# The first modulations of a decoder layer in four chunks of 256 features, with the first two inner tiles accumulated feature tile by feature tile

## The chip, the cores and the metric

The program runs on the 8 cores of one Trainium2 chip, all with the same instructions and each on its own tokens. A core has TensorE (PE, matmul), VectorE (DVE), ScalarE (ACT), GpSimd (POOL) and SyncE (SP, which only issues DMAs here); each engine works through its instructions in order and waits on semaphores. The metric is the device time of the slowest core in microseconds, lower is better.

## What is computed

One layer of a post-LN decoder block with adaptive modulation. `c` is a conditioning row, one for the prompt and one for the core's sample token:

```
mod = (silu(c) @ w_ada + b_ada).reshape(9, 1024)
h = x * (1 + mod[1]) + mod[0]
x = layer_norm(ALPHA * x + 0.5 * mod[2] * swiglu(h, ffn1_wg, ffn1_wu, ffn1_wd))
h = x * (1 + mod[4]) + mod[3]
x = layer_norm(ALPHA * x + mod[5] * mixer(h))          # windowed attention, two head groups
h = x * (1 + mod[7]) + mod[6]
x = layer_norm(ALPHA * x + 0.5 * mod[8] * swiglu(h, ffn2_wg, ffn2_wu, ffn2_wd))
swiglu(h) = (silu(h @ wg) * (h @ wu)) @ wd              # 1024 -> 2816 -> 1024
```

Each core handles 704 token columns (its own 128 prompt tokens, one sample token at column 128, and the keys that its attention needs). The change is in the first two lines only: mod[0], mod[1], the first `h`, and the first two of the 22 inner tiles of the first SwiGLU.

## The kernel before

Activations lie transposed: 8 feature tiles k of 128 features on the partitions, 704 token columns in two halves g of 352. To keep float32 accuracy, every operand is split into a high part (`hi`, rounded by ACT) and a low part (`lo`, the rest, subtracted by POOL or DVE), and each product is three matmuls (`mm3`, lines 463 to 465): hi by hi, hi by lo, lo by hi.

The start has these steps. Bias lines: PE multiplies one-hot columns (`HOT`, two DMAs of 970.7 KB together) in 15 pieces of up to 512 columns, DVE copies them back, and SP later writes them to DRAM (`lines_a`, `lines_b`). First modulations: `w_ada_first`, 1024 rows by 2048 columns (mod[0] and mod[1]), comes as eight DMAs of 1 MB into `ADA4`, one per feature tile k of `c`, in pieces of 8 KB per partition; PE accumulates the eight in bank 7 (line 1392, four matmuls per k side by side), DVE copies the result (`modrow`, line 1239), PE transposes it (line 1400), DVE adds the bias (`modT`, line 1244) and sets the scale `A9` (line 491) and shift `B9`. Then the input: for each half g and tile k DVE writes `HF` = A9 * Y + B9 (lines 554, 558), ACT writes the high part of `H` (line 575), POOL the low part (line 580).

Unit u = 2f + g is inner tile f for half g: gate and up products, 8 k by 2 by 3 = 48 matmuls, in banks 0 and 1 or 2 and 3 by turns (`up_pe`, line 587). The first two units (f = 0) go feature tile by feature tile as `H` comes; all others have `H` complete. After a unit, ACT takes the SiLU of the gate (`SIL`, line 630), DVE multiplies (`GF`, line 649), ACT and POOL split (`G`, lines 638, 643). Two inner tiles make a chunk c, and `FFN1_STEPS` gives the order on all engines: up of chunk 0, up of chunk 1, down of chunk 0 (96 matmuls in 16 groups, banks 4 to 7), up of chunk 2, down of chunk 1, and so on to chunk 10. DVE adds each down result to `Y` (line 659); the fifth group of a down step needs the bank that the first one's addition frees.

Beside this, DVE computes the other seven modulations itself: 56 tiles of `w_ada_t` (512 KB each, three buffers `ADAT`) are multiplied with the conditioning rows `CB` (lines 515, 518: two rows, prompt and sample), two tiles after each of three of a chunk's four `GF`. SP's DMAs are in one queue in program order, and the weights of a later tile stand behind an ADAT DMA that waits for a tile to be used (`ada_used`): the weight pieces are numbered q, wg and wu of inner tiles 0 to 3 being q = 0 to 7, wd of tiles 0 and 1 q = 8, 9; four raw buffers (`RAW`) and six split buffers (`Whi`, `Wlo`). A piece is rounded by ACT (line 447) and subtracted by POOL or DVE (line 454).

Of the kernel before, what the change touches and what calls it, by code (L numbers as in the profile page):

```python
# [215 lines left out]
def build(nc, io):  # L216
    ctx = ExitStack()
    with ctx:
# [310 lines left out]
        def full_by_act(stage, k):  # L529

            return stage == 1 and k % 2 == 1

        def input_dve(dve, stage, g):
            n = stage
            if stage:
                dve.wait_ge(ln_std, g + 1)
                dve.reciprocal(RSTD[g][:, :], RSTD[g][:, :]).then_inc(ln_rstd, 1)
                dve.wait_ge(ln_rstd, g + 1)
                scale_tile_dve(dve, g, 0)
            for k in range(KT):  # L540
                if stage == 0 and k % 2 == 0:
                    dve.wait_ge(x_in[k // 2], 16)
                if stage:
                    if k + 1 < KT:
                        scale_tile_dve(dve, g, k + 1)
                    dve.wait_ge(h_scaled, KT * g + k + 1)
                    if full_by_act(stage, k):
                        if g == 0:
                            dve.tensor_scalar(HF[g][:, k, P:P + 1], Y[:, k, P:P + 1], A9[n][:, k, 1:2], B9[n][:, k, 1:2],
                                              ALU.mult, ALU.add).then_inc(h_sample, 1)  # L550
                        continue
                ranges = [(0, P), (P + 1, TG)] if g == 0 else [(0, TG)]
# [1055 lines left out]
```

## Time and profile before

| | us |
|---|---|
| median of 3 runs | 1024.45 (1023.02 to 1024.52) |
| span of the profiled execution, slowest core | 1021.3 |
| spans of all eight cores | 1014.7 to 1021.3 |
| PE busy in that span | 920.0 (90%) |
| DVE busy | 586.6 (57%) |
| POOL busy | 387.8 (38%) |
| ACT busy | 287.1 (28%) |

The span runs from the first to the last instruction of the slowest core (core 1). For the profiled execution no device time is given beside the span; the median of the runs is 3.15 us above it. PE is the engine to look at: from about 50 us to the end of the first SwiGLU it is close to fully busy, so an idle stretch of PE at the start is not made up later. All times below are from the start of the span.

### The profile page before, as it was taken

The page shows a single profiled execution, that of the slowest core. Times are in us where ns is not written, and L with a number is a line of the kernel's source. Part 1 is how long each engine was busy: PE and PEld are TensorE (multiplying, and loading weights), DVE is VectorE, ACT ScalarE, POOL GpSimd, SP SyncE. Part 2 cuts the span into 40 slices and gives each one's busy share as a digit, 9 for nine tenths or more (in the row PEclk, how much of TensorE's full clock was granted, in tenths as well). Part 3 has the DMA queues.
Part 4 walks back from the last instruction along what each step waited for, and adds up shares of the span by engine and source line. Part 5 has one row for each costly group of instructions (what it writes and reads, how often), then busy time and mean ns, then how long its engine had stood idle before and what let it go on. Part 6 is the DMA issues. An engine that isn't in the chain of part 4 may idle for free.

```text
span 1021.3 us, 13881 instructions; the slowest of 8 cores (1014.7 to 1021.3 us)
## 1 busy us (share of the span) xinstructions
PE 920.0 (90%) x5568; PEld 850.8 (83%) x5568; DVE 586.6 (57%) x909; ACT 287.1 (28%) x432; POOL 387.8 (38%) x222
## 2 busy tenths in 40 slices
PE   5689999999999999999997977999999968887892
PEld 1279999999999999999997757997675868877892
DVE  2487948586685858572417588200212377777672
ACT  3142212212222212222122154210421234545541
POOL 0276525445444535444433255320110042455540
PEclk9599999999999999999998977999755678999896
DMA  8947638464463735344421215910360253776602
GB/s 251 322 150 244 186 109 225 135 214 148 154 191 111 222 120 195 111 130 80 127 63 41 65 35 120 220 42 1 129 147 25 64 177 117 228 221 204 207 1 21
DMA packets 57884, 141.73 MB, mean 139 GB/s; under 512 B 23029, under 2 KB 26885, under 8 KB 56070
## 3 DMA queue, kind: packets, MB, share of 16 engines
q1 hardware_dynamic: 57820, 140.84, 46.3%
q8 instruction: 44, 0.72, 0.3%
q14 instruction: 20, 0.16, 0.0%
HBM read 139.40 MB, written 8.69 MB: 145 GB/s over the span
## 4 chain that ended last, share of the span: by engine, by line
PE 70%; DVE 13%; ACT 6%; issue 5%; DMA 3%; SPq 2%; ACTq 0%; POOL 0%; DVEq 0%
PE psum L463 16%; PE psum L465 16%; PE psum L464 16%; PE psum L469 5%; ACT Whi L447 4%; PE psum L853 3%; DMA Y<-in_x_t 2%; DVE GF L1361 2%; DVE HF L554 2%; PE psum L786 2%; PE psum L470 2%; PE psum L686 2%; PE psum L821 1%; DVE JUNK L515 1%; DVE Y L527 1%
## 5 line engine op out<-in xcount | busy, mean ns | idle before, releaser
L454 POOL TENSOR_TENSOR Wlo<-RAW,Whi 128x1024 fp32r<-128x1024 f32 (+1 forms) x93 | 242.6, 2627 | 294.4 <-ACT Whi L447 294.4
L463 PE MATMUL psum<-H,Whi 128*128 128x352 f32 x784 | 254.3, 324 | 10.1 <-POOL H L580 5.8
L465 PE MATMUL psum<-H,Wlo 128*128 128x352 f32 x784 | 253.4, 323 | 0.0
L464 PE MATMUL psum<-H,Whi 128*128 128x352 f32 x784 | 253.3, 323 | 0.0
L447 ACT ACTIVATE Whi<-RAW 128x1024 fp32r<-128x1024 f32 x110 | 111.1, 1045 | 190.8 <-PE psum L465 119.8
L463 PEld LDWEIGHTS psum<-H,Whi 128*128 128x128 f32 x784 | 148.3, 189 | 12.1 <-issue 5.6
L469 PE MATMUL psum<-H,Whi 128*128 128x260 f32 x480 | 125.1, 357 | 27.7 <-DVE GU L1355 13.9
L464 PEld LDWEIGHTS psum<-H,Whi 128*128 128x128 f32 x784 | 148.3, 189 | 0.0
L465 PEld LDWEIGHTS psum<-H,Wlo 128*128 128x128 f32 x784 | 148.2, 189 | 0.0
L469 PEld LDWEIGHTS psum<-H,Whi 128*128 128x128 f32 x480 | 97.1, 202 | 31.8 <-DVE GU L1355 15.8
L463 PE MATMUL psum<-G,Whi 128*128 128x352 f32 x352 | 115.3, 328 | 8.3 <-DVE Y L659 8.3
L659 DVE SCALAR_TENSOR_TENSOR Y<-psum,G,Y 128x352 f32<-128x352 f32 x176 | 101.4, 580 | 34.5 <-PE psum L465 34.5
L643 POOL TENSOR_TENSOR G<-GF,G 128x352 fp32r<-128x352 f32 x44 | 53.2, 1209 | 172.9 <-ACT G L638 172.9
L465 PE MATMUL psum<-G,Wlo 128*128 128x352 f32 x352 | 114.6, 325 | 0.0
L464 PE MATMUL psum<-G,Whi 128*128 128x352 f32 x352 | 114.6, 325 | 0.0
L470 PE MATMUL psum<-H,Wlo 128*128 128x130 f32 x480 | 111.1, 232 | 0.0
L518 DVE CUSTOM_DVE_ANT_0 JUNK<-ADAT,CB 128x1024 f32<-128x1024 f32 x56 | 105.6, 1886 | 1.9
L470 PEld LDWEIGHTS psum<-H,Wlo 128*128 128x128 f32 x480 | 98.7, 206 | 0.1
L649 DVE TENSOR_TENSOR GF<-SIL,psum 128x352 f32<-128x352 f32 x44 | 22.8, 518 | 123.1 <-ACT SIL L630 123.1
L515 DVE CUSTOM_DVE_ANT_0 JUNK<-ADAT,CB 128x1024 f32<-128x1024 f32 x56 | 87.7, 1565 | 4.0
L463 PEld LDWEIGHTS psum<-G,Whi 128*128 128x128 f32 x352 | 67.3, 191 | 9.0 <-DVE Y L659 8.9
L630 ACT ACTIVATE SIL<-psum 128x352 f32<-128x352 f32 x44 | 20.4, 463 | 184.4 <-PE psum L465 184.4
(201 smaller groups left out, 1257.9 us busy)
## 6 DMA issues: line engine op xcount, KB each, us to landing
ADAT<-in_w_ada_t SPq DMA_DIRECT2D x56, 512.0 KB, 5.7
RAW<-in_ffn_wg SPq DMA_DIRECT2D x29, 512.0 KB, 4.7
RAW<-in_ffn_wu SPq DMA_DIRECT2D x29, 512.0 KB, 6.8
RAW<-in_ffn_wd SPq DMA_DIRECT2D x25, 512.0 KB, 6.0
ADA<-in_w_ada_first SPq DMA_DIRECT2D x8, 1024.0 KB, 21.1
RAWG<-in_ffn_wg SPq DMA_DIRECT2D x9, 512.0 KB, 5.0
RAWH<-in_ffn_wu SPq DMA_DIRECT2D x9, 512.0 KB, 4.7
rows_a<-lines_a SPq DMA_DIRECT2D x32, 138.8 KB, 6.0
```

Source lines behind the costliest of these rows:

```text
L447: act.activation(Whi[q % RINGS][:, 0:n], RAW[r][:, 0:n], ACT.Copy).then_inc(w_hi, 1)
L454: eng.tensor_tensor(Wlo[q % RINGS][:, 0:n], RAW[raw_slot(q)][:, 0:n], Whi[q % RINGS][:, 0:n].bitcast(F32), ALU.subtract).then_inc(split_by ...
L463: pe.matmul(out, whi, xhi, start=first, stop=False)
L464: pe.matmul(out, whi, xlo, start=False, stop=False)
L465: return pe.matmul(out, wlo, xhi, start=False, stop=last)
L469: pe.matmul(out[:, 0:2 * NQ], whi, x, start=first, stop=False)
L470: return pe.matmul(out[:, 0:NQ], wlo, x[:, 0, :], start=False, stop=last)
L515: dve.tensor_tensor_reduce(JUNK[:, :], ADAT[i % 3][:, :], CB[:, 0, :], 1.0, 0.0, ALU.mult, ALU.add, modT[:, t, 0:1]).then_inc(ada_junk, 1)
L518: dve.tensor_tensor_reduce(JUNK[:, :], ADAT[i % 3][:, :], CB[:, 1, :], 1.0, 0.0, ALU.mult, ALU.add, modT[:, t, 1:2]).then_inc(ada_used, 1)
L643: pool.tensor_tensor(G[c % 2][:, j, 1, group(g)], GF[u % 2][:, :], G[c % 2][:, j, 0, group(g)].bitcast(F32), ALU.subtract).then_inc(g_lo, 1)
L659: dve.scalar_tensor_tensor(Y[:, d, group(g)], b[:, 0:TG], G9[0][:, d, 0:1], Y[:, d, group(g)], ALU.mult, ALU.add).then_inc(y_evac, 1)
L853: last = pe.matmul(out, PT[u % 3][rows, i, :], V[rows, i, cols], start=(i == 0), stop=(i == blocks - 1))
```

## The change

The columns of mod[0] and mod[1] are taken in four chunks i of 256 features each, that is two feature tiles, k = 2i and 2i + 1. A chunk is two DMAs of 1 MB (128 partitions by 8 pieces of 256 columns, 1 KB a piece); `ADAC` 0 and 3 lie in the space of `ADAT` and half of `CB`, so `CB` and the first `ADAT` tiles are loaded after the last chunk is used. Per chunk PE makes eight matmuls (`ada4_pe`), DVE copies, PE transposes (`ada4_turn_pe`), DVE reduces, adds the bias twice and sets the scale (`ada4_mod_dve`). Weights and input tiles stand between the chunks in SP's queue. The first input is made for all 704 columns of a feature tile at a time, in two buffers `HF0`. Units 0 to 3 (inner tiles 0 and 1, both halves) are accumulated together over k in all eight banks, except the up product of unit 3, which waits for bank 7 until the last chunk is read (`last_up_pe`).

```diff
-            for k in range(KT):
-                sp.dma_start(ADA4[:, k, :], io["w_ada_first"][:, k, :]).then_inc(ada4_in[k], 16)
             sp.dma_start(vecT[:, :], io["vec_t"]).then_inc(rows_in, 16)
             sp.dma_start(xS[:, :, :], io["xs_t"]).then_inc(xs_in, 16)
-            for q in range(2):
-                fetch(sp, q)
             for i in range(4):
+                if i == 3:
+                    sp.wait_ge(ada4_done, 1)
+                for s in range(2):
+                    m = slice(D * s + 256 * i, D * s + 256 * i + 256)
+                    sp.dma_start(ADAC[i][:, :, 256 * s:256 * s + 256], io["w_ada_first"][:, :, m]).then_inc(ada4_in[i], 16)
+                if i < 2:
+                    fetch(sp, 2 * i)
+                    fetch(sp, 2 * i + 1)
                 sp.dma_start(Y[:, 2 * i:2 * i + 2, :], io["x_t"][:, 2 * i:2 * i + 2, :]).then_inc(x_in[i], 16)
...
             sp.dma_start(lines_b, HOT[0:NH, WIDE_A:]).then_inc(lines_out, 16)
+            sp.wait_ge(ada4_done, 4)
+            sp.dma_start(CB[:, :, :].rearrange("p n k -> p (n k)"), bass.AP(io["c_rows"].tensor, 0, [[0, P], [1, 2 * D]])).then_inc(cb_in, 16)
...
+        def ada4_pe(pe, i):
+            pe.wait_ge(ada4_in[i], 32)
+            need(pe, ada4_taken, i)
+            for r in range(2):
+                for j in range(4):
+                    last = pe.matmul(bank[7][32 * j:32 * j + 32, :], siluT[:, 4 * r + j, :], ADAC[i][:, 4 * r + j, :],
+                                     start=(r == 0), stop=(r == 1))
+            last.then_inc(ada4_done, 1)
...
+        def first_input_dve(dve, k):
+            if k % 2 == 0:
+                dve.wait_ge(x_in[k // 2], 16)
+            need(dve, h_lo, k - 1)
...
+        def first_up_pe(pe, k, units):
+            for u in units:
+                f, g = u // 2, u % 2
+                for which, name in enumerate(("ffn1_wg", "ffn1_wu")):
+                    if (u, which) == (3, 1):
+                        continue
...
+            for k in range(KT):
+                pe.wait_ge(h_lo, k + 1)
+                if k % 2 == 0:
+                    first_up_pe(pe, k, range(4))
+                    if k + 2 < KT:
+                        ada4_pe(pe, k // 2 + 1)
+                else:
+                    first_up_pe(pe, k, range(2))
+                    if k + 1 < KT:
+                        ada4_turn_pe(pe, k // 2 + 1)
+                    first_up_pe(pe, k, range(2, 4))
+            last_up_pe(pe)
...
+                need(pe, gf_done, u - 3 if c == 1 and j == 0 else u - 1)
```

What moves on PE, first before: the last modulation matmuls, the transposes, and then the first unit, whose 96 matmuls with the second follow without any other work between (waits in brackets: `ada4_in7` the eighth DMA, `ada4_evac` DVE's copy, `h_lo` POOL's low part of `H`).

```order
L1392 MATMUL psum<-ADA_55,siluT 32x512 [waits ada4_in7]
L1392 MATMUL psum<-ADA_55,siluT 32x512 x3
L1400 MATMUL psum<-ident,modrow 128x128 [waits ada4_evac,const_ready]
L1400 MATMUL psum<-ident,modrow 128x128 x3
L463 MATMUL psum<-H,Whi_56 128x352 [waits w_lo_dve,h_lo,w_lo_pool,line_evac]
L464 MATMUL psum<-H,Whi_56 128x352
L465 MATMUL psum<-H,Wlo_62 128x352
...
L463 MATMUL psum<-H,Whi_56 128x352 [waits h_lo]
```

And PE after: the end of feature tile 0 for four units, then chunk 1's modulation matmuls, feature tile 1 for units 0 and 1, the transposes, and feature tile 1 for units 2 and 3.

```order
L470 MATMUL psum<-H,Whi_63 128x352 [waits w_lo_dve]
L471 MATMUL psum<-H,Whi_63 128x352
L472 MATMUL psum<-H,Wlo_69 128x352
L531 MATMUL psum<-ADAC_58,siluT 32x512 [waits ada4_taken,ada4_in1]
L531 MATMUL psum<-ADAC_58,siluT 32x512 x7
L470 MATMUL psum<-H,Whi_61 128x352 [waits w_lo_pool,h_lo]
...
L472 MATMUL psum<-H,Wlo_68 128x352
L538 MATMUL psum<-ident,modrow 128x128 [waits ada4_evac]
L538 MATMUL psum<-ident,modrow 128x128 x3
```

The modulation work of chunks 1 to 3 now stands inside the stream of the first four units, and the matmuls that a chunk makes possible stand behind it.

ACT before, from the first weight pieces (`Whi` from `RAW`) to the first SiLU (`SIL`):

```order
L447 ACTIVATE Whi_57<-RAW_69 128x1024 [waits raw_in1]
L575 ACTIVATE H<-HF_53 128x352 [waits h_full] x8
L575 ACTIVATE H<-HF_54 128x352 [waits h_full] x8
L447 ACTIVATE Whi_58<-RAW_70 128x1024 [waits raw_in2]
L447 ACTIVATE Whi_59<-RAW_71 128x1024 [waits raw_in3]
L1148 ACTIVATE CB<-CB 128x2048 [waits cb_in]
L447 ACTIVATE Whi_60<-RAW_68 128x1024 [waits raw_in0]
L447 ACTIVATE Whi_61<-RAW_69 128x1024 [waits raw_in1]
L630 ACTIVATE SIL_84<-psum 128x352 [waits lines_out,up_done]
```

ACT after:

```order
L454 ACTIVATE Whi_62<-RAW_74 128x1024 [waits raw_in1]
L454 ACTIVATE Whi_63<-RAW_75 128x1024 [waits raw_in2]
L454 ACTIVATE Whi_64<-RAW_76 128x1024 [waits raw_in3]
L569 ACTIVATE H<-HF_55 128x704 [waits h_full]
L569 ACTIVATE H<-HF_56 128x704 [waits h_full]
...
L454 ACTIVATE Whi_65<-RAW_73 128x1024 [waits raw_in0,ada4_done]
L454 ACTIVATE Whi_66<-RAW_74 128x1024 [waits raw_in1]
L1223 ACTIVATE CB<-CB 128x2048 [waits cb_in]
L698 ACTIVATE SIL_89<-psum 128x352 [waits lines_out,up_done]
```

Pieces 2 and 3 moved ahead of the first rounding of `H`, and `CB` moved behind pieces 4 and 5.

## Rows read from the trace of the kernel before

**Rows 1.** Busy time of each engine by stretch; then granted clock, DMA share, GB/s:

```profile
65.60:69.75 4.15, 0.00 (x1) 0.00 (x1) 1.48 (x3) 3.44 (x4) 1.92 (x1) 1.00 0.00 0
69.75:86.97 17.22, 17.11 (x96) 16.82 (x97) 14.27 (x19) 3.85 (x7) 11.31 (x6) 0.90 0.62 166
86.97:121.60 34.63, 34.63 (x216) 34.37 (x216) 30.97 (x35) 8.36 (x14) 21.30 (x10) 1.00 0.72 225
121.60:123.80 2.20, 0.04 (x2) 0.00 (x1) 2.13 (x9) 1.00 (x2) 0.43 (x1) 1.00 0.52 196
123.80:137.40 13.60, 13.60 (x76) 13.60 (x77) 8.50 (x22) 1.62 (x3) 5.23 (x3) 0.87 0.48 150
150.00:197.00 47.00, 47.00 (x297) 47.00 (x297) 33.09 (x55) 9.65 (x14) 21.00 (x10) 1.00 0.59 169
```

**Rows 2.** Timeline, VectorE and TensorE, 69 to 124 us: start, length, what, [idle before, releaser]:

```profile
69.18 0.52 DVE L649 TENSOR_TENSOR GF<-SIL,psum 128x352 f32<-128x352 f32 x1 [2.67 <-ACT SIL L630]
...
71.31 3.27 DVE L518 CUSTOM_DVE_ANT_0 JUNK<-ADAT,CB 128x1024 f32<-128x1024 f32 x1
...
76.52 1.22 DVE L518 CUSTOM_DVE_ANT_0 JUNK<-ADAT,CB 128x1024 f32<-128x1024 f32 x1
...
86.39 0.52 DVE L649 TENSOR_TENSOR GF<-SIL,psum 128x352 f32<-128x352 f32 x1 [2.53 <-ACT SIL L630]
...
97.34 0.52 DVE L649 TENSOR_TENSOR GF<-SIL,psum 128x352 f32<-128x352 f32 x1 [2.81 <-ACT SIL L630]
...
122.25 0.52 DVE L649 TENSOR_TENSOR GF<-SIL,psum 128x352 f32<-128x352 f32 x1
...
123.80 0.43 PE L463 MATMUL psum<-G,Whi 128*128 128x352 f32 x1 [2.16 <-DVE Y L659]
```

**Rows 3.** Timeline, POOL and ACT, 67 to 86 us:

```profile
67.83 5.67 POOL L454 TENSOR_TENSOR Wlo<-RAW,Whi 128x1024 fp32r<-128x1024 f32 x2 [3.55 <-ACT Whi L447]
68.61 0.44 ACT L630 ACTIVATE SIL<-psum 128x352 f32<-128x352 f32 x1
...
84.95 1.06 ACT L447 ACTIVATE Whi<-RAW 128x1024 fp32r<-128x1024 f32 x1 [2.39 <-DMA RAW<-in_ffn_wu]
```

**Rows 4.** Timeline, 23 to 50 us: what waited for the opening DMAs:

```profile
23.77 1.06 PE L1392 MATMUL psum<-ADA,siluT 128*32 128x512 f32 x8
25.32 0.16 PEld L1392 LDWEIGHTS psum<-ADA,siluT 128*32 128x32 f32 x8 [0.47 <-DMA ADA<-in_w_ada_first]
...
38.06 1.93 PE L1392 MATMUL psum<-ADA,siluT 128*32 128x512 f32 x8 [0.78 <-DMA ADA<-in_w_ada_first]
...
46.41 1.64 DVE L554 TENSOR_SCALAR HF<-Y,A,B 128x128 f32<-128x128 f32 x2 [0.18 <-DMA Y<-in_x_t]
...
49.17 1.66 DVE L554 TENSOR_SCALAR HF<-Y,A,B 128x128 f32<-128x128 f32 x2 [0.19 <-DMA Y<-in_x_t]
```

**Rows 5.** DMA view of two stretches, 641 to 646 and 1011 to 1019 us: packets and sizes:

```profile
DMA packets 2357, 1.09 MB, mean 218 GB/s; under 512 B 1732, under 2 KB 2232, under 8 KB 2357
...
DMA packets 1040, 0.53 MB, mean 66 GB/s; under 512 B 16, under 2 KB 1040, under 8 KB 1040
...
q1 hardware_dynamic: 1040, 0.53, 74.9%
```

**Rows 6.** Timeline, 40 to 48 us, from the transposes to the first unit:

```profile
40.90 1.09 PE L1400 MATMUL psum<-ident,modrow 128*128 128x128 f32 x4 [0.91 <-DVE modrow L1239]
...
42.02 0.77 DVE L1244 TENSOR_TENSOR modT<-psum,vecT 128x8 f32<-128x8 f32 x4 [1.27 <-PE psum L1400]
...
44.66 0.65 DVE L554 TENSOR_SCALAR HF<-Y,A,B 128x128 f32<-128x128 f32 x2
...
45.52 0.50 ACT L575 ACTIVATE H<-HF 128x352 fp32r<-128x352 f32 x1 [2.85 <-DVE HF L558]
...
46.10 1.82 POOL L580 TENSOR_TENSOR H<-HF,H 128x352 fp32r<-128x352 f32 x2 [2.86 <-ACT H L575]
...
47.17 0.63 PE L463 MATMUL psum<-H,Whi 128*128 128x352 f32 x1 [5.19 <-POOL H L580]
```

More of the change, by code:

```diff
@@ L242, in build @@
         HF = [arena.at(f"HF{g}", [P, KT, TG], F32, at["G"] + 16 * T * (1 - g)) for g in range(2)]
-        ADA4 = arena.at("ADA4", [P, KT, 2048], F32, at["H"])
+        HF0 = [arena.at(f"HF0{i}", [P, T], F32, at["G"] + 16384 + 4 * T * i) for i in range(2)]
+        assert 16384 + 8 * T <= 32 * T and 16384 <= 3 * 4096 + 8192 and RINGS == 6
+        ADAC = [arena.at(f"ADAC{i}", [P, KT, 512], F32, o) for i, o in enumerate(
+            (at["ADAT"], at["G"], at["RING"] + 8192 * 4, at["ADAT"]))]
         Whi = [arena.at(f"Whi{i}", [P, D], F32R, at["RING"] + 8192 * i) for i in range(RINGS)]
@@ new lines, in first_input_lo @@
+        def first_input_lo(pool, k):
+            pool.wait_ge(h_hi, k + 1)
+            pool.tensor_tensor(H[:, k, 1, :], HF0[k % 2][:, :], H[:, k, 0, :].bitcast(F32), ALU.subtract).then_inc(h_lo, 1)
+        def first_up_pe(pe, k, units):
[4 more added lines that the diff above has]
+                        continue
+                    hi, lo = weights(pe, name, f)
+                    ks = slice(k * P, (k + 1) * P)
+                    last = mm3(pe, bank[2 * u + which][:, 0:TG], hi[:, ks], lo[:, ks], H[:, k, 0, group(g)], H[:, k, 1, group(g)],
+                               k == 0, k == KT - 1)
+                if k == KT - 1 and u < 3:
+                    last.then_inc(up_done, 1)
@@ L525, in scale_tile_dve, with last_up_pe, h_at @@
+        def last_up_pe(pe):
+            hi, lo = weights(pe, "ffn1_wu", 1)
+            pe.wait_ge(ada4_taken, 4)
+            for k in range(KT):
+                ks = slice(k * P, (k + 1) * P)
+                last = mm3(pe, bank[7][:, 0:TG], hi[:, ks], lo[:, ks], H[:, k, 0, group(1)], H[:, k, 1, group(1)],
+                           k == 0, k == KT - 1)
+            last.then_inc(up_done, 1)
+        def h_at(g, k):
+            return KT + KT * g + k + 1
         def scale_tile_dve(dve, g, k):
@@ L527, in scale_tile_dve @@
             dve.tensor_tensor(Y[:, k, group(g)], Y[:, k, group(g)], RSTD[g][:, :], ALU.mult).then_inc(h_scaled, 1)
[L529 to L539, printed above, removed]
-            for k in range(KT):
[L541 to L552, printed above, removed]
-                for a, b in ranges:
-                    last = dve.tensor_scalar(HF[g][:, k, a:b], Y[:, k, g * TG + a:g * TG + b], A9[n][:, k, 0:1],
-                                             B9[n][:, k, 0:1], ALU.mult, ALU.add)
@@ L611, in down_pe @@
                 pe.wait_ge(g_lo, unit(c, 1, g) + 1)
+                if c == 0:
+                    pe.wait_ge(gf_done, 4)
                 for d in range(KT):
@@ L1089, in _ @@
                 split_lo(pool, q)
-            for g in range(2):
-                input_lo(pool, 0, g)
+            for k in range(KT):
+                first_input_lo(pool, k)
             for q in range(2, RINGS):
@@ L1142, in _ @@
                 split_hi(act, q)
-            for g in range(2):
-                input_hi(act, 0, g)
-            for q in range(2, 4):
+            for k in range(KT):
+                if k == 0:
+                    for q in range(2, 4):
+                        split_hi(act, q)
+                first_input_hi(act, k)
+            act.wait_ge(ada4_done, 3)
+            for q in range(4, RINGS):
                 split_hi(act, q)
@@ L1148, in _ @@
             act.activation(CB[:, :, :], CB[:, :, :], ACT.Silu).then_inc(cb_ready, 1)
-            for q in range(4, RINGS):
-                split_hi(act, q)
             q = RINGS
```

173 lines of the change are left out of this document (101 added, 72 removed).

## The prediction, made before the changed kernel was run

> **What bounds the kernel now.** I read the busy time by stretch first [rows 1]. From 150 to 197 us, a full chunk, TensorE is busy all 47.00 us with 297 matmuls recorded, 0.158 us each at the full granted clock. A unit of 48 matmuls is then 7.6 us. So the first SwiGLU, once it runs, is bound by TensorE, and a delay of it is a delay of the end. What is left to win or lose lies before about 137 us: the start at 47.17 [rows 6], an idle stretch of 4.15 us and one of 2.20 us, and after each a stretch at a mean granted clock of 0.90 and 0.87, which costs 10% of 17.22 or 13% of 13.60, 1.7 us, per restart [rows 1].
>
> Then the timeline of VectorE [rows 2], since the second idle stretch ends with it. From the first GF at 69.18 to the eighth at 122.25 VectorE does twelve modulation tiles; the matmul of the fifth down group starts at 123.80, released by VectorE's addition to Y. I call this start D and the first GF T0: D is 54.6 us after T0. Up to there TensorE's own work is not the limit: from 86.97 to 121.60 it only reaches the fifth group earlier [rows 1]. So two chains set D: what releases the first GF, and what VectorE, with ScalarE and the weights that SP sends behind the modulation tiles, does from there. After D all is as before, so the change in D is the change in the time.
>
> **What sets T0 before.** The first unit is long done; ScalarE rounds all of H, four pieces and CB first, and the SiLU comes at 68.61 [rows 3], 0.57 before T0. After the change unit 0 is complete only with feature tile 7, so T0 hangs on the interleaved stream.
>
> **Start of that stream.** The eight modulation DMAs land 3.18 us apart, from the fourth at 25.32 to the eighth at 38.06, so their stream begins at 12.6; two input tiles take 2.76 (46.41 to 49.17), and the weight pair with two of these 8.35 (38.06 to 46.41), so a pair of weights takes 2.8 [rows 4]. In the new queue order chunk 0 lands at 12.6 + 6.4 = 19.0, weights 0 and 1 at 21.8, the input at 24.6, chunk 1 at 31.0, weights 2 and 3 at 33.8. ScalarE takes pieces 2 and 3 before it rounds the first tile, so this tile waits for weights that it did not wait for: the last split takes 1.06 [rows 3], the rounding 0.8, POOL 1.8, handovers 0.2. TensorE starts at 37.7 if pieces of 1 KB cost nothing extra. VectorE's part hides: its copies of the bias lines and the first scale are done by about 33.
>
> The price of 1 KB pieces stands in no row. Lower end: nothing, the rate of the 8 KB pieces, 0.40 us a piece and engine (3.18 us, 8 pieces on each of 16 engines) [rows 4]; a gain is left out, as the moved bytes are the same. Upper end: the store at the end, 1040 packets of about 516 B in 74.9% of 8 us, 0.092 us each, 11.8 us for a chunk's 128 pieces an engine [rows 5]. Nearer is a stretch of mostly small loads, 2357 packets in 5 us, 0.034 us each at a mean of 463 B [rows 5]. On the line from there to the 8 KB piece, 1 KB costs 0.060 us, a chunk 7.7 instead of 6.4. Two chunks stand before the start, so I add 2.6 and start TensorE at 40.3; the range keeps 0 and 10.8.
>
> The small-load row says that 1 KB is not yet free. The Trainium skill (DMA: Bandwidth & Descriptors, Specifications) says that a transfer runs at line rate from 512 B up. By it the 2.6 would be nothing and the sum below 2.6 us lower; no run here shows 1 KB loads yet.
>
> **The loop of the stream.** Per chunk, TensorE in its order does: an even feature tile for four units, 21 matmuls, 3.3 us; the next chunk's modulation, eight matmuls in two sets of 1.06, 2.1 us [rows 4]; the odd tile for units 0 and 1, 12 matmuls, 1.9 us; the transposes; then 9 matmuls, 1.4 us. Then it must wait for the even tile of the new chunk, whose scale has only now left the transposes. That hand-over is read step by step [rows 6]: transposes to VectorE 1.1 (40.90 to 42.02); four small VectorE steps at 0.19 (0.77 for four), 0.8; the input 0.86 for 352 columns (44.66 to 45.52), taken as 1.2 for 704; ScalarE 0.50 for 352 and 1.06 for 1024 [rows 3], so 0.8; POOL 0.91 for 352, so 1.8; three handovers, 0.2. In sum 5.9, of which the 1.4 of matmuls hide a quarter. The idle of about 3.5 us lies between the two that dropped the clock, so each restart gets the 1.7. A cycle is 3.3 + 1.7 + 2.1 + 1.9 + 5.9 = 14.9. The DMA needs less for it (7.7 + 2.8, with weights 2.8 more), so from the second chunk on the transfers no longer bound it.
>
> Three cycles from 40.3 end at 85.0. Tile 6 takes 5.0, unit 0 of tile 7 another 1.0: the first unit is done at 91.0, and with 0.57 for SiLU and handover **T0 is 91.5, against 69.18**. CB and the first modulation tiles, now loaded after the last chunk is read (about 77), arrive before that (3.2 and 1.6 us each), and pieces 4 and 5 and CB on ScalarE fit before 91. So they cost nothing; if chunk 3 were read after 85, they would.
>
> **From T0 to D.** The same twelve tiles in the same order. One gain: POOL's splits of pieces 4 and 5 ran beside the first tile (67.83 to 73.5) [rows 3], where a pass of VectorE took 3.27 against 1.22 alone [rows 2]; now they are nearly over at T0. That gives 2.1. The SiLU of unit 2 still waits for piece 7, which SP sends behind a modulation tile (landing before 84.95 [rows 3], GF at 86.39 [rows 2]). Units 2 and 3 are already done then, and TensorE cannot use this: unit 6 needs the fifth GF (T0 + 28, 97.34 before). So D = 91.5 + 54.6 - 2.1 = 144.0, 20.2 later than 123.80. TensorE's share after T0 (2.4 + 3.8 + 30.3 + 3.8 = 40.3) lies below the 52.5 and gains nothing.
>
> **Sum.** The profiled span of 1021.3 becomes 1041.5; the median of the runs stands 3.15 above the span, so 1044.6.
>
> **Rivals.** *The hand-over is hidden (faster).* If H came as fast as TensorE takes it, T0 would be 40.3 + 7 x 3.3 + 1.7 + 6.3 + 3.3 (transposes) + 1.6 = 76.3, and with VectorE undisturbed, twelve tiles at 2.8, eight GF at 0.45, waits of 2.53 and 2.81 and 1 for the gate, D would be T0 + 43.5 = 119.8: 1020.4. It decides when T0 plus the tail falls below 123.80. Against it is TensorE's order: the transposes stand three quarters through a cycle, and only 9 matmuls behind them. *The clock holds.* With 3.5 us idle not enough to drop it, three times 1.7 fall away: 1039.5. *Small pieces cost what the store's do.* Then 8.2 more: 1052.8; for it speaks that only the store has pieces near this size, against it that it writes DRAM. *The stream does not interleave*, that is, all runs at the end together and D stays: within 0.2% of 1024.45; only if the tail shrinks by just what T0 loses.
>
> **Numbers.** Forecast 0.62, clock holds 0.17, small pieces dear 0.13, hidden hand-over 0.05, no change 0.03. The range takes the clock case with free pieces and a shorter tail (1034) up to the dear pieces (1053). About 0.2%, 2 us, is what a measurement here can tell from no change; faster 0.05, same 0.03, slower 0.92.
>
> **What would show it.** In the new profile: the first up matmul at about 40; TensorE idle about 3.5 us ahead of feature tiles 2, 4 and 6, each time released by POOL's H; cycles of 15 us; the first GF near 91 and D near 144; after it TensorE fully busy. The prediction is wrong if the first GF comes before about 75, or if D follows it by clearly less than 50.

## The result and the profile after

| | before | after |
|---|---|---|
| median of 4 runs, us | 1024.28 (1023.02 to 1024.52) | 1051.67 (1050.54 to 1060.37) |
| ratio of the times | | 1.0294, interval 1.025 to 1.0337 |
| span of the profiled execution, us | 1021.3 | 1048.5 |
| first up matmul / first GF / start of the fifth down group, us | 47.17 / 69.18 / 123.80 | 47.60 / 97.39 / 150.08 |

The change made the kernel slower, as forecast, but by 27 us instead of 20 (forecast 1044.6, range 1034 to 1053). Three runs lie between 1050.5 and 1052.8. In the one at 1060.37 the cores of one die had a clock of 0.885 to 0.905, which the ratio includes (by the means without it 1051.29 / 1024.03 = 1.0266), while from here on executions with a die at a lower clock that lie over 1.5% above the kernel's fastest are left out.

First the busy time by stretch of the changed kernel on its slowest core, which answers to [rows 1]. The columns are the stretch, its length, busy time of PE, PEld, DVE, ACT and POOL, the granted clock, the DMA share and GB/s.

```profile
35.84:47.60 11.76, 0.04 (x1) 0.03 (x1) 7.79 (x12) 2.79 (x3) 2.03 (x1) 0.50 0.99 300
...
59.49:62.56 3.07, 0.00 (x1) 0.00 (x1) 1.37 (x5) 1.58 (x2) 1.72 (x2) 1.00 0.97 251
62.56:67.67 5.11, 5.11 (x21) 4.89 (x22) 0.00 (x0) 0.00 (x0) 1.60 (x1) 0.67 0.73 267
...
73.58:76.65 3.07, 0.01 (x1) 0.00 (x0) 1.38 (x5) 1.58 (x2) 1.72 (x2) 1.00 0.01 3
76.65:87.66 11.01, 11.01 (x62) 9.05 (x62) 1.95 (x7) 0.00 (x0) 1.59 (x1) 0.85 0.13 45
...
90.74:97.70 6.96, 6.96 (x34) 6.96 (x35) 0.31 (x1) 3.28 (x4) 6.30 (x3) 0.77 0.55 188
97.70:150.08 52.38, 41.72 (x250) 41.14 (x248) 47.32 (x62) 12.85 (x22) 27.94 (x14) 0.92 0.67 211
177.00:224.00 47.00, 47.00 (x297) 47.00 (x296) 33.15 (x55) 9.65 (x14) 21.08 (x10) 1.00 0.56 164
```

TensorE is idle for 11.76 us ahead of its first up matmul, then 3.07 us in every cycle, and each restart runs at a lower mean clock (21 matmuls in 5.11 us at 0.67). In the idle before 76.65 the DMA engines do almost nothing (share 0.01), so TensorE isn't waiting for data there. From the first GF to the fifth down group TensorE works 41.72 of 52.38 us, while VectorE works 47.32. A later full chunk (177 to 224) is as before: 47.00 us with 297 matmuls.

The timeline of TensorE and VectorE gives the releasers (start, length, what, [idle before, releaser]):

```profile
27.79 3.64 PE L531 MATMUL psum<-ADAC,siluT 128*32 128x512 f32 x16 [10.13 <-DMA ADAC<-in_w_ada_first]
...
47.60 0.63 PE L470 MATMUL psum<-H,Whi 128*128 128x352 f32 x1 [11.72 <-issue]
...
62.56 0.43 PE L470 MATMUL psum<-H,Whi 128*128 128x352 f32 x1 [3.07 <-POOL H L573]
...
76.65 0.51 PE L470 MATMUL psum<-H,Whi 128*128 128x352 f32 x1 [3.07 <-POOL H L573]
...
81.75 1.92 PE L531 MATMUL psum<-ADAC,siluT 128*32 128x512 f32 x16
83.61 0.43 PE L470 MATMUL psum<-H,Whi 128*128 128x352 f32 x1
...
85.63 0.60 PE L538 MATMUL psum<-ident,modrow 128*128 128x128 f32 x4
...
90.74 0.66 PE L470 MATMUL psum<-H,Whi 128*128 128x352 f32 x1 [3.07 <-POOL H L573]
...
97.39 0.52 DVE L717 TENSOR_TENSOR GF<-SIL,psum 128x352 f32<-128x352 f32 x1 [8.35 <-ACT SIL L698]
97.82 1.22 DVE L518 CUSTOM_DVE_ANT_0 JUNK<-ADAT,CB 128x1024 f32<-128x1024 f32 x1
...
148.53 0.52 DVE L717 TENSOR_TENSOR GF<-SIL,psum 128x352 f32<-128x352 f32 x1
...
150.08 0.66 PE L470 MATMUL psum<-G,Whi 128*128 128x352 f32 x1 [4.65 <-DVE Y L727]
```

The first chunk's modulation matmuls wait 10.13 us for the DMA. That the stream's first matmul is put down to "issue" hides the same thing: ScalarE gets weights 2 and 3 only at 42.37, and the first H is rounded behind them:

```profile
28.92 1.06 ACT L454 ACTIVATE Whi<-RAW 128x1024 fp32r<-128x1024 f32 x1 [13.19 <-DMA RAW<-in_ffn_wg]
...
42.37 1.06 ACT L454 ACTIVATE Whi<-RAW 128x1024 fp32r<-128x1024 f32 x1 [11.14 <-DMA RAW<-in_ffn_wg]
43.66 1.06 ACT L454 ACTIVATE Whi<-RAW 128x1024 fp32r<-128x1024 f32 x1 [0.24 <-DMA RAW<-in_ffn_wu]
44.62 0.77 ACT L569 ACTIVATE H<-HF 128x704 fp32r<-128x704 f32 x1
```

So three losses are to be told apart: **landing** (when the stream starts), **loop** (its cycles) and **tail** (first GF to fifth down group).

### The profile page after: what moved, and what is told of

Its sections match the earlier page's. It is cut to its first block, busy times and chain, and to the rows that moved or that the text cites. A ratio compares the mean times of both kernels' runs of the same rounds, so it can differ in the third digit from the quotient of the medians.

```text
span 1048.5 us, 13904 instructions; the slowest of 8 cores (1038.1 to 1048.5 us)
## 1 busy us (share of the span) xinstructions
PE 922.8 (88%) x5580; PEld 859.1 (82%) x5580; DVE 581.4 (55%) x914; ACT 285.3 (27%) x424; POOL 385.5 (37%) x214
## 4 chain that ended last, share of the span: by engine, by line
PE 71%; DVE 13%; issue 6%; ACT 5%; DMA 3%; POOL 1%; SPq 0%; ACTq 0%; DVEq 0%
PE psum L470 16%; PE psum L471 16%; PE psum L472 16%; PE psum L476 4%; ACT Whi L454 4%; PE psum L921 3%; DVE GF L1441 2%; DMA ADAC<-in_w_ada_first 2%; DVE JUNK L518 2%; PE psum L854 2%; PE psum L477 1%; PE psum L754 1%; PE psum L889 1%; DVE Y L604 1%; DVE YQ L1033 1%
## 5 line engine op out<-in xcount | busy, mean ns | idle before, releaser
L470 PE MATMUL psum<-H,Whi 128*128 128x352 f32 x784 | 257.3, 328 | 26.9 <-issue 11.7
L471 PE MATMUL psum<-H,Whi 128*128 128x352 f32 x784 | 255.8, 326 | 0.0
L470 PEld LDWEIGHTS psum<-H,Whi 128*128 128x128 f32 x784 | 150.6, 192 | 30.7 <-issue 14.4
L454 ACT ACTIVATE Whi<-RAW 128x1024 fp32r<-128x1024 f32 x110 | 111.3, 1046 | 195.5 <-PE psum L472 120.4
L471 PEld LDWEIGHTS psum<-H,Whi 128*128 128x128 f32 x784 | 150.4, 192 | 0.0
L470 PE MATMUL psum<-G,Whi 128*128 128x352 f32 x352 | 115.6, 328 | 10.8 <-DVE Y L727 10.8
L476 PEld LDWEIGHTS psum<-H,Whi 128*128 128x128 f32 x480 | 96.7, 202 | 32.2 <-DVE GU L1435 16.0
L472 PE MATMUL psum<-G,Wlo 128*128 128x352 f32 x352 | 114.7, 326 | 0.0
L470 PEld LDWEIGHTS psum<-G,Whi 128*128 128x128 f32 x352 | 67.5, 192 | 11.5 <-DVE Y L727 11.4
## 6 DMA issues: line engine op xcount, KB each, us to landing
ADAC<-in_w_ada_first SPq DMA_DIRECT2D x8, 1024.0 KB, 16.8
```

The source lines that it names most:

```text
L454: act.activation(Whi[q % RINGS][:, 0:n], RAW[r][:, 0:n], ACT.Copy).then_inc(w_hi, 1)
L470: pe.matmul(out, whi, xhi, start=first, stop=False)
L471: pe.matmul(out, whi, xlo, start=False, stop=False)
L472: return pe.matmul(out, wlo, xhi, start=False, stop=last)
L476: pe.matmul(out[:, 0:2 * NQ], whi, x, start=first, stop=False)
```

## The experiments

Each kernel is the changed one with one edit, except where it says otherwise; all compute the whole layer. Ratios are to the kernel before, timed beside it; it took 1021 to 1024 us in these sessions, so two kernels of different sessions are better compared by their ratios than by their times. The times in the trace are medians of the eight cores of the profiled execution, in us, with the range over the cores where it matters, since the slowest one counts. They vary from one execution to the next: e9 leaves the start as it is in the changed kernel and has the first up matmul at 45.8 instead of 47.5.

| kernel | first up matmul | first GF | first addition to Y, 0.6 ahead of the fifth down group | ratio (interval) |
|---|---|---|---|---|
| before | 47.4 | 69.4 | 123.5 | 1 |
| changed | 47.5 (41.9 to 48.5) | 97.1 | 148.9 | 1.0294 (1.025 to 1.0337) |
| e1 constants in two loads each | 44.1 (39.2 to 47.9) | 93.8 | 145.9 | 1.0244 (1.0228 to 1.0259) |
| e2 8 KB pieces | 37.9 (36.5 to 38.7) | 87.7 | 140.2 | 1.0175 (1.0158 to 1.0192) |
| e5 2 KB pieces | 42.1 (39.7 to 44.7) | 92.2 | 144.4 | 1.0242 (1.0225 to 1.0259) |
| e6 two queues | 43.7 (42.0 to 46.5) | 93.4 | 145.5 | 1.0213 (1.0191 to 1.0235) |
| e3 loop undone | | 78.9 (73.1 to 83.3) | 134.1 | 1.0085 (1.0059 to 1.0111) |
| e7 one chunk ahead | 45.1 (40.5 to 51.2) | 81.5 | 133.9 | 1.0121 (1.01 to 1.0143) |
| e9 light tail | 45.8 (39.8 to 49.8) | 95.8 | 138.1 | 1.0157 (1.0142 to 1.0172) |
| e4 before, light tail | 47.0 | 69.0 | 120.5 | 0.9987 (0.9977 to 0.9997) |
| e8 loop undone, 8 KB, light | 56.1 | 65.6 | 119.8 | 0.9971 (0.996 to 0.9982) |
| e11 ahead, 8 KB | 37.6 | 72.0 | 124.4 | 1.0023 (1.0013 to 1.0034) |
| e12 ahead, 8 KB, light | 38.0 | 71.9 | 114.7 | 0.9895 (0.9877 to 0.9913) |

### Landing: 8 KB pieces (e2)

Theory: the 1 KB pieces hold the queue up. Rival: the two loads of bias constants (`HOT`, 35 partitions) ahead of the chunks do (e1).

```diff
-                    sp.dma_start(ADAC[i][:, :, 256 * s:256 * s + 256], io["w_ada_first"][:, :, m]).then_inc(ada4_in[i], 16)
+                    ks = slice(4 * s, 4 * s + 4)
+                    sp.dma_start(ADAC[i][:, ks, :], io["w_ada_first"][:, i, ks, :]).then_inc(ada4_in[i], 16)
...
-        "w_ada_first": w_ada[:, :2 * D].reshape(KT, P, 2 * D).transpose(1, 0, 2),
+        "w_ada_first": w_ada[:, :2 * D].reshape(KT, P, 2, 4, 256).transpose(1, 3, 0, 2, 4).reshape(P, 4, KT, 512),
```

> The changed kernel with the first modulation columns laid out chunk by chunk in DRAM, so that each 1 MB load has one piece of 8 KB per partition instead of eight of 1 KB. Theory Q and rival P both say: chunk 0 at 19 to 21, first unit at 38 to 41, first GF at 88 to 91, fifth down group at 140.5 to 143.5, time 6 to 9 us below the changed kernel (about 1044). A third reading, that the late landing comes from the new order of the queue, says no change.

Measured: 1041.06 us median against 1051.67, some 10 us, more than the 6 to 9 expected; in the traces the first addition to Y comes 8.7 us earlier. Timeline of its slowest core:

```profile
19.85 3.64 PE L531 MATMUL psum<-ADAC,siluT 128*32 128x512 f32 x16 [1.77 <-DMA ADAC<-in_w_ada_first]
...
38.20 0.63 PE L470 MATMUL psum<-H,Whi 128*128 128x352 f32 x1 [7.61 <-issue]
...
52.76 0.50 PE L470 MATMUL psum<-H,Whi 128*128 128x352 f32 x1 [3.06 <-POOL H L573]
...
87.36 0.52 DVE L717 TENSOR_TENSOR GF<-SIL,psum 128x352 f32<-128x352 f32 x1 [8.24 <-ACT SIL L698]
...
139.73 0.66 PE L470 MATMUL psum<-G,Whi 128*128 128x352 f32 x1 [4.67 <-DVE Y L727]
```

Chunk 0 is used at 19.85 instead of 27.79, the stream starts 9.4 us earlier, and the loop and the tail behind it are as they were (3.06 us idle; 52.4 us from the first GF to the group). With the price of the pieces gone the forecast's own 37.7 for a start at no extra price is met. The 9.4 us are 256 pieces for each of 16 engines (two chunks of 128), so a delay of 0.037 us a piece beside the 0.050 that 1 KB takes in an 8 KB piece [rows 4]: 0.087 us a piece. This is not the time that an engine works on one. Where nearly all packets of the changed kernel are 1 KB, its DMA view (12 to 14 us, slowest core) gives 0.987 x 16 x 2 / 470 = 0.067 us a packet:

```profile
DMA packets 470, 0.47 MB, mean 237 GB/s; under 512 B 7, under 2 KB 470, under 8 KB 470
...
q1 hardware_dynamic: 470, 0.47, 98.7%
```

Over all cores, in the 38 stretches of 2 us between 8 and 44 us with at least 95% of the packets from 512 B to under 2 KB, it is 0.062 (0.048 to 0.087). So some 3 to 4 of the 9.4 us are the engines' own time on the pieces. Nor is the delay even: 7.9 of the 9.4 us are there when chunk 0, half of the pieces, is used.

### Landing: the rival (e1)

```diff
-                sp.dma_start(HOT[:, a:b], io["const_hot"][:, a:b]).then_inc(hot_in[i], 16)
+                sp.dma_start(HOT[0:32, a:b], io["const_hot"][0:32, a:b]).then_inc(hot_in[i], 16)
+                sp.dma_start(HOT[32:, a:b], io["const_hot"][32:, a:b]).then_inc(hot_in[i], 16)
```

> The changed kernel with one edit: each of the two bias-line loads, 35 partitions, is issued as 32 partitions and 3 partitions. In the changed kernel chunk 0 lands at 27.7 us instead of the forecast 20.3 and TensorE starts its first unit at 47.6. Theory Q (the queue): many 1 KB pieces fill SP's DMA queue, so it can look ahead only about one MB, and the DMA engines that do not carry the 35-partition loads run dry while the others lag. Then an even spread lets chunk 0 land at 21 to 23, the first unit starts at 41 to 43, the first GF comes at 91 to 93, and the time falls by 4.5 to 6.5 us. Rival P (the pieces): 1 KB pieces are slow by themselves. Then chunk 0 lands within 1.5 us of 27.7 and the time within 1.5 us of the changed kernel.

Measured: 1048.33 us median, about 3 us less, between the two expectations. On the median core chunk 0 is used at 24.1 instead of 26.7 (24.6 in e7 and 27.5 in e9, which leave these loads as they are), on the slowest core the stream starts at 47.9, as in the changed kernel. The constants may share in the delay; that they do was not shown. They do not cause it alone, since e2 removes all of it with them unchanged.

### Landing: 2 KB pieces (e5) and two queues (e6)

e5 lays the weights out with the chunk as third of four dimensions, so a piece is 512 columns; e6 sends half of chunks 0 and 1 from ScalarE's queue.

```diff
e5:
-                    sp.dma_start(ADAC[i][:, :, 256 * s:256 * s + 256], io["w_ada_first"][:, :, m]).then_inc(ada4_in[i], 16)
+                    sp.dma_start(ADAC[i][:, ks, :], io["w_ada_first"][:, ks, i, :]).then_inc(ada4_in[i], 16)
e6:
-                for s in range(2):
+                for s in range(1 if i < 2 else 2):
...
+            def second_half(i):
+                act.dma_start(ADAC[i][:, :, 256:512], io["w_ada_first"][:, :, D + 256 * i:D + 256 * i + 256]).then_inc(ada4_in[i], 16)
```

> The changed kernel with the first modulation weights laid out so that a chunk's pieces are 2 KB instead of 1 KB; bytes, order of the queue and all work as in the changed kernel. The first up matmul starts at 47.5 us with 1 KB pieces (median of the cores) and at 37.9 with 8 KB pieces. Theory P (each piece has a fixed price beside its bytes, on an engine or in the queue): half as many pieces, so half of the 9.6 us is left, first up at 42 to 44, time 1046 to 1048. Theory T (below some size a piece is dear, above it free): first up at 38 to 39, time 1041 to 1043.

> The changed kernel with the second half of chunks 0 and 1 issued from ScalarE's own DMA queue, pieces of 1 KB as before. Theory L (one queue doesn't keep the 16 engines fed with 1 KB pieces; in the changed kernel they are busy only 0.76 of 20 to 30 us, and SP's issues take up to 12 us): two queues overlap, the busy share from 20 to 40 us rises to 0.95 or more, chunk 0 is used before 24 and the first up matmul starts at 40 to 44, time 1042 to 1047. Theory E (the engines themselves take longer for the small pieces): bytes per busy time stay as they are, the first up matmul stays at 46 to 48, time within 2 us of the changed kernel's.

Measured: e5 1048.16 us, the first up matmul at 42.1, which is 4.2 of the 9.6 us left with half the pieces: the price goes roughly with the number of pieces, it does not vanish at 2 KB. The time lies just above what that expects (1046 to 1048), as the slowest core starts at 44.7. e6 1045.76 us, the first up matmul at 43.7: inside what two overlapping queues should bring, though chunk 0 is used at 25.3 and not before 24, which is within what it varies by itself (24.6 in e7, 27.5 in e9). The busy share tells that the single queue is only a part. The same stretch, 10 to 40 us, on the slowest core of the changed kernel, and then of e2, e5 and e6:

```profile
10.00:40.00 30.00, 13.79 (x49) 3.70 (x47) 12.44 (x24) 6.76 (x5) 2.35 (x1) 0.93 0.88 234
```

```profile
10.00:40.00 30.00, 17.66 (x54) 6.09 (x53) 17.46 (x29) 9.79 (x8) 4.64 (x3) 1.00 0.99 329
```

```profile
10.00:40.00 30.00, 15.81 (x48) 4.24 (x46) 12.95 (x25) 7.26 (x5) 2.37 (x1) 1.00 0.99 297
```

```profile
10.00:40.00 30.00, 13.39 (x50) 3.72 (x50) 12.34 (x24) 9.83 (x6) 2.38 (x1) 0.94 0.94 261
```

With 1 KB pieces the engines are idle for 12% of the stretch, and while busy they move 234 / 0.88 = 266 GB/s against 329 / 0.99 = 332. The 2 KB pieces fill the idle share and still move less (297). The second queue brings the share to 0.94 and 261 / 0.94 = 278 GB/s while busy. On the median core the shares are 0.895, 0.99, 0.985 and 0.94, and the rates while busy 280, 328, 303 and 296 GB/s. So the price has two parts: an engine works longer for a byte in small pieces, and it is left idle at times. Which is larger is not shown, since the stretch does not hold the same transfers in each kernel, and e7 and e9, with the queue as it was, already differ in the share (0.92 and 0.87). How a queue comes to run dry was not tried further. In e2 and e5 the place of the pieces in DRAM changes with their size; the two were not told apart.

### Loop: undone (e3) and one chunk ahead (e7)

Theory: the 3.07 us are the hand-over from the transposes to POOL's H, with too few matmuls to cover it. Rival: the tiles wait for data. e3 makes all four chunks' modulations first and then unit after unit; e7 keeps the interleaving but takes the modulation matmuls a chunk ahead and the transposes to the end of the even tile (with VectorE's copy moved likewise).

```diff
e3:
+            for i in range(1, 4):
+                ada4_pe(pe, i)
+                ada4_turn_pe(pe, i)
+            for u in range(4):
+                for k in range(KT):
+                    pe.wait_ge(h_lo, k + 1)
+                    first_up_pe(pe, k, (u,))
e7:
+            ada4_pe(pe, 1)
             for k in range(KT):
...
                     if k + 2 < KT:
-                        ada4_pe(pe, k // 2 + 1)
+                        ada4_turn_pe(pe, k // 2 + 1)
...
-                    if k + 1 < KT:
-                        ada4_turn_pe(pe, k // 2 + 1)
+                    if k + 3 < KT:
+                        ada4_pe(pe, k // 2 + 2)
```

> The changed kernel, chunks kept as they are, with TensorE's interleaving undone: all modulation matmuls and transposes of chunks 1 to 3 stand ahead of the first unit, and units 0 to 3 then run one after the other, each over all eight feature tiles. Theory T (the first GF sets the time: the fifth down group follows it by about 52.5 us in VectorE's and ScalarE's chain): chunk 3 lands at about 60, the first unit is done 12 to 15 us later, the first GF at 73 to 77 instead of 97.4, the fifth down group at 126 to 130, time 1026 to 1031. Rival: what costs the time is that units 0 to 3 use all eight banks and the loads of CB and the modulation tiles come late; then the tail grows and the time stays above 1040.

> The changed kernel with TensorE's modulation matmuls one chunk further ahead: chunk 1's before the first feature tile, the transposes right behind the even tile, the next chunk's matmuls inside the odd tile. The forecast's theory (the idle 3.07 us ahead of tiles 2, 4 and 6 is the hand-over from the transposes to POOL's H that too few matmuls cover, and it drops the clock): 5 us of matmuls now cover it, the idle falls below 1 to 2 us, cycles of 14.1 us become 10 to 11, the first GF comes at 83 to 86 instead of 97, time 1037 to 1041. Rival (the tiles wait for their data: chunk or input late): cycles stay at 13 to 14, time above 1047.

Measured: e3 1032.07 us, just above its 1026 to 1031, e7 1035.93 us, just below its 1037 to 1041. Timeline of e7's slowest core:

```profile
51.25 0.66 PE L470 MATMUL psum<-H,Whi 128*128 128x352 f32 x1 [2.70 <-POOL H L573]
...
57.16 0.60 PE L538 MATMUL psum<-ident,modrow 128*128 128x128 f32 x4
...
66.37 0.60 PE L538 MATMUL psum<-ident,modrow 128*128 128x128 f32 x4
...
75.71 0.60 PE L538 MATMUL psum<-ident,modrow 128*128 128x128 f32 x4
...
80.84 0.43 PE L470 MATMUL psum<-H,Whi 128*128 128x352 f32 x1 [1.15 <-POOL H L573]
```

From one set of transposes to the next it is 9.2 and 9.3 us, where the changed kernel has cycles of 14.1; one idle time of 1.15 us is left, and behind it TensorE runs at the full clock (1.00 from 80.84 to 86.00). The rival falls for the 3.07 us: the weights land no earlier here, on this core even later, and that idle is gone. It is not wholly false, though: with the hand-over covered, four of the other cores now wait for a chunk's DMA inside the loop, up to 5.63 us. From the start of the stream to the first GF it is 35 us instead of 50 on the median core (33.7 to 41.6). In e3 the expected first GF of 73 to 77 was missed on seven of eight cores. With all four chunks ahead of the units the price of the last two counts too, and the last one's matmuls start at 65.49 on the slowest core, released by the DMA (with 8 KB pieces, in e8, at 50.9 on the median core):

```profile
65.49 3.64 PE L531 MATMUL psum<-ADAC,siluT 128*32 128x512 f32 x16 [7.08 <-DMA ADAC<-in_w_ada_first]
```

### Tail: lighter (e9), and the same on the kernel before (e4)

Theory: VectorE's twelve modulation tiles set the 52 us. Rival: TensorE or the weights do. Both kernels do four instead of six tiles beside the first two chunks, and the others later.

```diff
-                if q - 3 < NADA:
-                    adat_fetch(sp, q - 3)
+                if 3 <= q - 6 < NADA:
+                    adat_fetch(sp, q - 6)
...
-                            if tile < min(6 * (c + 1), NADA):
+                            if tile < min(4 * (c + 1) if c < 2 else 6 * (c + 1) - 4, NADA):
```

> The kernel before, with VectorE's own modulation tiles spread otherwise: four instead of six in each of the first two chunks (the other four are done at the end of the first SwiGLU), and SP's loads of them moved three weight pieces later so that weights don't wait for them. Theory T: the chain of VectorE from the first GF to the first addition into Y is shorter by four tiles, 12 to 14 us, TensorE becomes the limit there, the idle 2.2 us before the fifth down group and the restart after it (1.7) go: 1020 to 1021.5. Rival: the chain is not the limit (weights or ScalarE are), no change within 1 us; or the later loads cost elsewhere, slower.

> The changed kernel with four instead of six modulation tiles on VectorE beside each of the first two chunks' units (the eight tiles not done there follow in the later chunks' slots; nothing left out). In the changed kernel the first GF comes at 97.4 us and the fifth down group 52.7 later. The forecast's theory (from the first GF on VectorE's twelve tiles set the fifth down group, TensorE has slack because units 0 to 3 are already done): with eight tiles the stretch is 35 to 42 us, the group starts at 132 to 139, time 1034 to 1042. Rival (TensorE's own work or the weights set that stretch): 49 us or more, time above 1047. In the kernel before the same edit took only 3 us off that start, since there SiLU waits for TensorE at three of the eight units.

Measured: e9 1037.03 us, the tail to the first addition 42.3 instead of 52.1 on the median core, 42.9 to the group: just beyond the 35 to 42 expected, far from the rival's 49. First GF and first addition on its slowest core:

```profile
100.07 0.52 DVE L717 TENSOR_TENSOR GF<-SIL,psum 128x352 f32<-128x352 f32 x1 [8.48 <-ACT SIL L698]
...
142.36 0.58 DVE L727 SCALAR_TENSOR_TENSOR Y<-psum,G,Y 128x352 f32<-128x352 f32 x1
```

The theory holds for the changed kernel, until TensorE is the limit: it is busy 40.20 of the 42.50 us from 100.50 to 143.00. On the kernel before the same edit gives 1022.31, a ratio of 0.9987, some 1 us, where up to 3 were expected. The first addition comes 3.0 us earlier there (120.5); where the other 2 us went was not followed. VectorE there waits for the SiLU, and so for TensorE:

```profile
90.06 0.52 DVE L649 TENSOR_TENSOR GF<-SIL,psum 128x352 f32<-128x352 f32 x1 [0.92 <-ACT SIL L630]
97.67 0.52 DVE L649 TENSOR_TENSOR GF<-SIL,psum 128x352 f32<-128x352 f32 x1 [7.10 <-ACT SIL L630]
...
120.55 0.52 DVE L649 TENSOR_TENSOR GF<-SIL,psum 128x352 f32<-128x352 f32 x1 [4.61 <-ACT SIL L630]
```

### Together: a version that beats both (e8, e11, e10, e12)

e8 joins the edits of e3, e2 and e9; e11 those of e7 and e2; e10 and e12 are one kernel with those of e7, e2 and e9, timed twice. Its TensorE loop reads:

```diff
+            ada4_pe(pe, 1)
             for k in range(KT):
                 pe.wait_ge(h_lo, k + 1)
                 if k % 2 == 0:
                     first_up_pe(pe, k, range(4))
                     if k + 2 < KT:
-                        ada4_pe(pe, k // 2 + 1)
+                        ada4_turn_pe(pe, k // 2 + 1)
...
+                    ks = slice(4 * s, 4 * s + 4)
+                    sp.dma_start(ADAC[i][:, ks, :], io["w_ada_first"][:, i, ks, :]).then_inc(ada4_in[i], 16)
...
+                            if tile < min(4 * (c + 1) if c < 2 else 6 * (c + 1) - 4, NADA):
```

> Chunks in 8 KB pieces, the loop undone (all four chunks' modulations first, then units 0 to 3 one after another) and, as in the lightened kernel before, four modulation tiles instead of six beside each of the first two chunks' units. Nothing left out. If landing and loop are the whole loss and the two edits add up: last chunk landed at about 46, first up matmul at 50 to 53, first GF at 61 to 65, fifth down group at 112 to 117, time 1013 to 1018, faster than both. If T0 is not what sets the end then the time stays within 3 us of the kernel before.

> The change with two of the three repairs: chunks in 8 KB pieces and the modulation matmuls one chunk further ahead; VectorE's twelve modulation tiles as in the kernel before and the changed one. Nothing left out. First GF at 70 to 72, as with all three repairs. The forecast's tail (twelve tiles, 52.5 us from the first GF to the fifth down group) puts that group at 122 to 125, so the time within 3 us of the kernel before: the whole earlier start is then lost in the tail. Rival (the tail shrinks by itself once units 0 to 3 are done early): the group before 118, time below 1017.

> The change kept, with the three repairs together: chunks in 8 KB pieces, modulation matmuls one chunk further ahead in the interleaved stream, four instead of six tiles beside the first two chunks. Nothing left out. If the three losses are separate and add up: first up matmul at 37 to 39, no idle above 2 us ahead of a feature tile, first GF at 72 to 76, fifth down group 35 to 42 later, at 108 to 117, against 123.5 in the kernel before, time 1008 to 1017, faster than both. If they overlap (the hand-over hides behind the landing, or the shorter tail behind TensorE): 1018 to 1024.

> The kernel with all three repairs once more, for its ratio to the kernel before: first GF at 70 to 72, fifth down group at 113 to 115, time 1009 to 1013 against about 1021 to 1024, ratio 0.986 to 0.992. If the gain was one of the two undisturbed runs alone: ratio above 0.995.

Measured: e8 1020.67 us (0.9971), e11 1026.10 (1.0023), e12 1013.49 (0.9895). Of e10 two times count, 1010.24 and 1011.61 beside 1019.85 to 1021.78 of the kernel before, which is too few for an interval; e12 gives it. The time of e12 is half a microsecond above what was expected of it, its ratio within.

e8 missed its expectation of 1013 to 1018. Its first GF comes at 65.6, just above the 61 to 65 expected, but units one after another tie the tail to TensorE. In the busy time of its slowest core TensorE never rests from the last transposes on:

```profile
56.59:119.00 62.41, 62.41 (x393) 62.41 (x394) 37.98 (x50) 18.18 (x26) 34.99 (x17) 1.00 0.61 194
```

e11 starts its stream ten us ahead of the kernel before, but its first GF is 2.6 us later (72.0 against 69.4), as four units and no longer two are added up ahead of it. What it has won by then is that units 2 and 3 are done, and that is lost in the tail. VectorE and TensorE of its slowest core:

```profile
98.97 0.52 DVE L717 TENSOR_TENSOR GF<-SIL,psum 128x352 f32<-128x352 f32 x1 [2.81 <-ACT SIL L698]
99.54 0.66 PE L470 MATMUL psum<-H,Whi 128*128 128x352 f32 x1 [6.61 <-DVE GF L717]
...
125.37 0.66 PE L470 MATMUL psum<-G,Whi 128*128 128x352 f32 x1 [4.29 <-DVE Y L727]
```

TensorE waits 6.61 us for VectorE's fifth GF, and 4.29 for its addition. With four tiles less, e12, both waits shrink to about 1 us, and the group starts 11.5 us earlier:

```profile
36.81 0.66 PE L470 MATMUL psum<-H,Whi 128*128 128x352 f32 x1 [3.46 <-POOL H L573]
...
65.22 0.43 PE L470 MATMUL psum<-H,Whi 128*128 128x352 f32 x1 [1.15 <-POOL H L573]
...
70.44 0.52 DVE L717 TENSOR_TENSOR GF<-SIL,psum 128x352 f32<-128x352 f32 x1 [6.93 <-ACT SIL L698]
...
92.59 0.43 PE L470 MATMUL psum<-H,Whi 128*128 128x352 f32 x1 [1.31 <-DVE GF L717]
...
113.85 0.43 PE L470 MATMUL psum<-G,Whi 128*128 128x352 f32 x1 [0.89 <-DVE Y L727]
```

The ratios of e2, e7 and e9 lie 1.19, 1.73 and 1.37% below the changed kernel's, 4.3% in sum; together they bring 4.0%. With 1.0266 for the changed kernel it is 3.5% in sum and 3.7% together. The traces say the same (medians over the cores): alone, e2 brings the start forward by 9.6 us, e7 shortens the way from there to the first GF by 14.6, e9 the tail by 9.8; in e12 the three are 9.5, 15.8 and 9.3. So the three losses are separate and nearly add up.

## Why the prediction was right or wrong

**The step that failed: the price of the 1 KB pieces.** The prediction bounded it between 0 and 10.8 us and took 2.6, as the time that an engine works on the pieces, 0.060 us each, with engines that are never idle. It measured 9.4 on the slowest core (e2) and 9.6 on the median core (7.9 with e9's start in place of the changed kernel's, from the same code). The engine's time itself was near: 0.062 to 0.067 us a packet, 3 to 4 us in all. The rest is what the prediction put at nothing: the engines are busy 0.88 and not 0.99 of the 30 us, which alone is 3.3 us, and SP, whose issues the working leaves out, is in one for up to 11.84 us. These parts overlap and were not taken apart; why the engines run idle stays open. The rival that was given 0.13 is what came true in size, 1052.8 against 1051.67, but by chance: its reason was that small pieces cost an engine a store's 0.092 us, and the 1 KB packets took 0.062 to 0.067.

The rule cited from the Trainium skill (DMA: Bandwidth & Descriptors, Specifications), line rate from 512 B up, would have made this term nothing. The runs differ: 234 GB/s with 1 KB pieces, 297 with 2 KB and 329 with 8 KB, in the same stretch of the same queue, with 0.062 us an engine for 1 KB against 0.050 within 8 KB. The measurement decides.

**The landing otherwise.** Stream start without the extra price: forecast 37.7, measured 37.9 (e2). That it hangs on weights 2 and 3 and on ScalarE's order is what the rows show (42.37, 43.66, then 44.62).

**The loop.** Cycles of 14.9 were forecast; they were 14.96, 14.09 and 14.09. In parts (from 76.65): even tile with the clock's restart 5.10 (5.0 forecast), modulation 1.86 (2.1), odd tile for two units 2.02 (1.9), hand-over 5.11 (5.9). The idle is 3.07 (3.5) and is released by POOL's H each time. The hand-over was overpriced, 0.5 of the 0.8 us in the transposes, which run at the full clock here (0.60 at 85.63 with a granted clock of 1.00, where they took 1.09 before [rows 6] with 0.50); over three cycles the loop gave back 1.6 us. That the hand-over is the cause of the 3.07 us, and not data, is shown by e7. The rival "the clock holds" falls with the stretch at 0.67. The rival of a hidden hand-over falls for this order of the code, and e7 is what it would look like.

**T0 and the tail.** Last tile pair to the first GF: 6.65 (6.5 forecast). Tail: 52.69 against 52.5, with POOL's splits of pieces 4 and 5 done at 97.04, before the first GF, and the first tile's passes at 1.22 us, as the 2.1 us of gain assumed. CB and the first modulation tiles cost nothing: the first pass follows the first GF at once (97.82). That VectorE sets the tail and TensorE has slack is shown by e9.

**The sum.** Start +7.3 (47.60 against 40.3), cycles -1.6, the rest +0.3: the fifth group is at 150.08 instead of 144.0, 6.1 late. The span is 7.0 late, so behind the group 0.9 us more went by than in the kernel before; this was not followed. The step from span to median (3.15 before, 1051.67 - 1048.5 = 3.2 after) held by luck: the profiled execution itself took 1050.56 us, 2.1 above its span, and the rest of the step is the median's distance from that one execution. 1051.67 lies inside the range, at its upper edge, but the ratio, 1.0294, would put the time at 1054.4, beyond it; 1.0266 would give 1051.5.

## What to carry to other kernels

The time that a DMA engine works on a piece is not the whole price of small pieces: ask also whether the queue keeps the engines fed and how long the issue takes. Where rows of a trace bound such a price from far apart and none has the size in question (463 and 516 B here, for 1 KB), give the case of the upper end more than 0.13. A load cut into chunks for an early start lost time here until the chunk's pieces were long (worth 10 us) and the code put as many matmuls between the steps of a hand-over as the hand-over lasts (worth some 15 us). And an earlier start is worth nothing by itself while another engine's side work sets the next deadline: e11 lost 0.2% and e4 gained 0.1%, e12 with both gained 1%.
